# Gated DeltaNet layer on 8 cores: decay exponents from DMA-spread sums of g, and key norms from the Gram diagonal

**Profiler page.** One profiled execution on the slowest core, in us unless ns is written; L12 is line 12 of the kernel. 1 busy time (PEld: TensorE's weight loads), 2 busy tenths in 40 slices (PEclk: granted clock), 3 DMA queues, 4 the chain that ended last, 5 costly groups with the idle time before them and its releaser, 6 DMA issues. The chain is left out here.

```text
span 591.7 us, 10622 instructions; the slowest of 8 cores (587.7 to 591.7 us)
## 1 busy us (share of the span) xinstructions
PE 541.0 (91%) x4002; PEld 432.6 (73%) x4002; DVE 347.6 (59%) x690; ACT 299.0 (51%) x704; POOL 218.0 (37%) x266
## 2 busy tenths in 40 slices
PE   0489899999999899999999999999989999998992
PEld 0367778777778677888888888878777778876761
DVE  0345656556899655545425456679985543436664
ACT  4543574545656433555435444665554345547640
POOL 2255656755101520322426366720043040402730
PEclk9999899999999999999999999999999999998997
DMA  8992122626222550202011332542244322228970
GB/s 233 317 335 99 35 73 54 133 57 140 81 72 72 140 146 4 71 1 73 28 45 37 77 93 73 130 93 73 79 141 91 85 72 72 73 81 230 281 227 35
DMA packets 49203, 62.85 MB, mean 106 GB/s; under 512 B 28288, under 2 KB 36864, under 8 KB 48128
## 3 DMA queue, kind: packets, MB, share of 16 engines
q1 hardware_dynamic: 49152, 62.17, 36.7%
HBM read 55.34 MB, written 6.82 MB: 105 GB/s over the span
## 5 line engine op out<-in xcount | busy, mean ns | idle before, releaser
L1459 POOL TENSOR_TENSOR w_lo<-w_raw,w_hi 128x256 fp32r<-128x256 f32 x144 | 118.3, 853 | 230.0 <-ACT w_hi L809 227.6
L512 PE MATMUL bank<-h_lo,w_hi 128*128 128x512 f32 (+1 forms) x432 | 169.7, 398 | 0.0
L512 PE MATMUL bank<-h_hi,w_hi 128*128 128x512 f32 (+1 forms) x432 | 167.2, 392 | 1.0 <-ACT w_hi L809 1.0
L512 PE MATMUL bank<-h_hi,w_lo 128*128 128x512 f32 (+1 forms) x432 | 115.9, 391 | 0.0
L512 PEld LDWEIGHTS bank<-h_hi,w_hi 128*128 128x128 f32 x432 | 82.6, 191 | 20.8 <-issue 9.5
L512 PEld LDWEIGHTS bank<-h_lo,w_hi 128*128 128x128 f32 x432 | 82.6, 191 | 14.3 <-issue 3.3
L1082 DVE SCALAR_TENSOR_TENSOR cvv<-pre,cw,cvv 128x512 f32<-128x512 f32 x96 | 77.2, 804 | 26.9 <-ACT cvv L830 25.6
L512 PEld LDWEIGHTS bank<-h_hi,w_lo 128*128 128x128 f32 x432 | 75.5, 192 | 14.4 <-issue 1.0
L809 ACT ACTIVATE w_hi<-w_raw 128x1024 fp32r<-128x1024 f32 x48 | 50.7, 1055 | 46.1 <-PE bank L512 33.2
L1082 DVE SCALAR_TENSOR_TENSOR kc<-pre,cw,kc 128x512 f32<-128x512 f32 x48 | 43.1, 899 | 25.6 <-ACT kc L830 24.8
L822 ACT ACTIVATE pre<-bank 128x512 f32<-128x512 f32 x48 | 28.2, 588 | 21.5 <-PE bank L512 20.5
(11 more groups left out here) (226 smaller groups left out, 936.5 us busy)
## 6 DMA issues: line engine op xcount, KB each, us to landing
w_raw<-in_w_all SPq DMA_DIRECT2D x56, 512.0 KB, 4.5
v<-in_ada_mod SPq DMA_DIRECT2D x4, 1024.0 KB, 17.7
n_dram<-nv SPq DMA_DIRECT2D x16, 256.0 KB, 3.7
blk<-in_w_all SPq DMA_DIRECT2D x8, 512.0 KB, 7.4
nv<-in_x SPq DMA_DIRECT2D x4, 512.0 KB, 7.4
tx<-in_x SPq DMA_DIRECT2D x4, 512.0 KB, 12.0
kc<-in_ada_mod SPq DMA_DIRECT2D x2, 1024.0 KB, 22.9
t_dram<-blk SPq DMA_DIRECT2D x4, 512.0 KB, 3.5
```

The lines of the kernel that those rows point to most:

```text
L512: i = mm(bank[n % 2][:, 0:QCOLS] if kind == "q" else bank[n % 2][:, :], w[:, t % 2, k * P:(k + 1) * P], src[:, k, cols], start=(r == 0), s ...
L1459: i = tt(w_lo[:, n % 2, j:j + 256], w_raw[:, n % 2, j:j + 256], w_hi[:, n % 2, j:j + 256].bitcast(F32), ALU.subtract)
```

**Old kernel.**

| what | value |
|---|---|
| measured time, median of 3 | 593.23 us (593.22 to 594.76) |
| profiled execution, its own time | 593.4 us |
| its span, slowest core | 591.7 us |
| TensorE matmul busy | 541.0 us (91%) |
| VectorE busy | 347.6 us (59%) |
| ScalarE busy | 299.0 us (51%) |
| GpSimd busy | 218.0 us (37%) |
| idle TensorE before its first transpose (L565), and a second wait there | 17.3 us, 5.0 us |

**Task.**

```python
h = rms_norm(x, norm_w) * (1.0 + scale) + shift
qkv, z, b, a = split_cols(h @ w_in, ...)
q, k, v = split(silu(causal_short_conv(qkv, conv_w)))
q = l2_norm(q) * DK ** -0.5
k = l2_norm(k)                      # k * rsqrt(sum(k * k) + eps)
beta = sigmoid(b)
g = -exp(a_log) * softplus(a + dt_bias)
gc = cumsum(g, axis=-1)             # inside a chunk
decay = exp(where(incl, gc[..., :, None] - gc[..., None, :], -inf))
A = where(strict, einsum('bhnid,bhnjd->bhnij', k * beta, k) * decay, 0)
tri = A + eye                       # inverted, then a scan over the chunks
o = gated_delta_rule(...)           # uses attn = (q k^T) * decay
y = (rms_norm(o, norm_w) * silu(z)) @ w_out
x = rms_norm(x + gate * y, final_norm_w)
```

**Patch.** The decay exponents are no longer made by TensorE. The cumulative sums of g, taken from the middle of the chunk, are made once by TensorE, stored to DRAM, and read back by SyncE spread over all partitions, 256 KB for each half head. GpSimd masks each row with affine_select, and ScalarE applies Exp with the negated sum as its bias, 128 columns at a time. The sums of squares of k are taken by VectorE from the diagonal of the product of k with itself, times the identity; the transposes of k and ScalarE's squares go. The products run earlier and use four PSUM banks. The start is changed as well: row powers and scaling of x in three parts, the order of the first loads, and shorter steps for the modulation.

```diff
-TURNED = [n for n, job in enumerate(JOBS) if job[0] in "kv"]
+TURNED = [n for n, job in enumerate(JOBS) if job[0] == "v"]
-DECAY_SLOTS = ((4, 5, 7, 8, 9, 10, 11, 12), (3, 4, 6, 7, 8, 9, 11, 12))
-GRAM_SLOTS = ((5, 7, 8, 9, 11, 12, 13, 13), (4, 6, 7, 9, 10, 12, 13, 13))
+DECAY_SLOTS = ((5, 5, 7, 7, 9, 9, 11, 12), (2, 3, 5, 6, 8, 9, 11, 12))
+N_SLOTS = ((6, 8, 10, 13), (4, 7, 10, 13))
-        SIDES[_b + 3 * _i + 2].append(("turn", _b + 3 * _i))
-        SIDES[_b + 3 * _i + 3].append(("turn", _b + 3 * _i + 1))
+        for _n in range(2):
+            SIDES[_b + 3 * _i + 2 + _n].append(("gram", GH * _g + _i, _n))
+        for _n in range(2):
+            SIDES[_b + N_SLOTS[_g][_i]].append(("n", GH * _g + _i, _n))
+        GRAM_BANK = (CHAIN_Q, DECAY, CHAIN_A, GRAM)
@@ SyncE
+            def load_row(e):
+                h, half = divmod(e, 2)
+                if e == 0:
+                    sp.wait_ge(S["gc_rows_out"], 1)
+                    sp.dma_start(gc_dram, gc_rows).then_inc(S["gc_stored"], 16)
+                    sp.wait_ge(S["gc_stored"], 16)
+                wait(sp, "decay_exp", e - 1)
+                wait(sp, "merge_d", 2 * GH * (h // GH))
+                at = (h * NCH + half * HCH) * P
+                row = bass.AP(gc_dram.tensor, at, [[0, P], [P, HCH], [1, P]])
+                sp.dma_start(gc_row[e % 2], row).then_inc(row_in[e % 2], 16)
+            sp.dma_start(mod_b[:, :, :], mod_rows).then_inc(S["mod_in"], 16)
+            load_ada(0)
             load_tile(0)
-            load_ada(0)
-            sp.dma_start(mod_b[:, :, :], mod_rows).then_inc(S["mod_in"], 16)
@@ TensorE
+                pe.wait_ge(S["mid_done"], 1)
+                mm(bank[VALUES][0:HEADS * NCH, 0:P], gt, from_mid, start=True, stop=True).then_inc(S["sums_mm"], 1)
-                for i, m in enumerate((upto[:, :], after[:, :], ones[:, :])):
+                for i, m in enumerate((upto[:, :], after[:, :], ones[:, :], from_mid)):
-            def decay_exponents(h, half):
-                ...
-                mm(bank[DECAY][:, :], after[:, :], gu.rearrange("p c t -> p (c t)"), start=True, stop=True
-                   ).then_inc(S["decay_mm"], 1)
             def gram(h, half):
                 e = 2 * h + half
-                wait(pe, "n_done", e)
+                pe.wait_ge(S["silu_done"], GJ * (h // GH) + 3 * (h % GH) + half + 1)
+                ...
+                    wait(pe, "n_done", e - 3)
-                    p = mm(bank[GRAM][:, c * P:(c + 1) * P], k_c, k_c, start=True, stop=True)
+                    p = mm(bank[GRAM_BANK[e % 4]][:, c * P:(c + 1) * P], k_c, k_c, start=True, stop=True)
@@ ScalarE
-                    if kind == "k":
-                        i = go(src, src, ACT.Square, accum_out=k_ss[:, h, j:j + 1])
-                go(decays[half].rearrange("p c t -> p (c t)"), bank[DECAY][:, :], ACT.Exp).then_inc(S["decay_exp"], 1)
+                for c in range(HCH):
+                    p = go(decays[half][:, c, :], gc_row[half][:, c, :], ACT.Exp,
+                           bias=neg_gc[:, h, half * HCH + c:half * HCH + c + 1])
+                p.then_inc(S["decay_exp"], 1)
-            for t in (5, 7):
-                go(x_t[t], x_t[t], ACT.Copy, scale=xrs[:, t:t + 1]).then_inc(S["x_scaled_act"], 1)
+            go(x_t[5], x_t[5], ACT.Copy, scale=xrs[:, 5:6]).then_inc(S["x_scaled_act"], 1)
@@ VectorE
+            def square_sums(h, half):
+                e = 2 * h + half
+                dve.wait_ge(S["kk_done"], e + 1)
+                wait(dve, "kk_squares", e - 1)
+                for c in range(HCH):
+                    j = half * HCH + c
+                    i = stt(out=diag_junk[:, j, :], in0=bank[GRAM_BANK[e % 4]][:, c * P:(c + 1) * P], scalar=1.0,
+                            in1=ident[:, :], op0=ALU.mult, op1=ALU.mult, accum_out=k_ss[:, h, j:j + 1])
+                i.then_inc(S["kk_squares"], 1)
+            def scale_x(part):
+                dve.wait_ge(S["x_pow"], part + 1)
+                for t in ((0, 1, 2, 3), (4, 6), (7,))[part]:
+                    ts(x_t[t], x_t[t], xrs[:, t:t + 1], None, ALU.mult).then_inc(S["x_scaled"], 1)
@@ GpSimd
-            def mask_g(e):
-                ...
-                tt(gu, upto[:, :].unsqueeze(1).to_broadcast([P, HCH, P]),
-                   g_tab[:, h, half * HCH:(half + 1) * HCH].unsqueeze(2).to_broadcast([P, HCH, P]), ALU.mult
-                   ).then_inc(S["gu_done"], 1)
+            def mask_row(e):
+                pool.wait_ge(row_in[e % 2], 16 * (e // 2 + 1))
+                for c in range(HCH):
+                    row = gc_row[e % 2][:, c, :]
+                    i = nc.gpsimd.affine_select(out=row, in_=row, compare_op=ALU.is_ge, fill=-1e30, base=0,
+                                                pattern=[[1, P]], channel_multiplier=-1)
+                i.then_inc(S["row_masked"], 1)
```

More of the change, by code:

```diff
@@ L86 @@
         SIDES[_b + DECAY_SLOTS[_g][_n]].append(("decay", *_half))
-        SIDES[_b + GRAM_SLOTS[_g][_n]].append(("gram", *_half))
     for _n in range(16):
@@ L105 @@
     SIDES[_s].append(("values", O_ORDER[_n]))
-_RANK = dict(tables=0, exponents=0, norm=1, gate=2, gram=3, decay=4, invert=5, queries=6, spread=6, merge=7, chain=8,
+_RANK = dict(tables=0, exponents=0, norm=1, n=2, gate=2, gram=3, decay=4, invert=5, queries=6, spread=6, merge=7, chain=8,
              turn=9, values=10)
@@ L116 @@
 INVERT_PARTS = len(INVERT_STEPS) - 1
-PE_PARTS = dict(tables=1, turn=1, decay=1, gram=1, queries=2, merge=4, chain=3, values=1)
+PE_PARTS = dict(tables=1, turn=1, gram=1, queries=2, merge=4, chain=3, values=1)
 def side_parts(n):
     parts = [(side, part) for side in SIDES[n] if side[0] in PE_PARTS for part in range(PE_PARTS[side[0]])]
-    if len(parts) == 1 and parts[0][0][0] == "turn":
+    if len(parts) == 1 and parts[0][0][0] in ("turn", "gram"):
         return [(parts[0][0], 0, MM // 2)]
@@ L215, in build @@
         y_ss = sb("y_ss", [P, 2])
+        neg_gc = sb("neg_gc", [P, HEADS, NCH])
         ap, kt = scratch[:, 0, 0:GH, :], scratch[:, 0, GH:, :]
-        gu = scratch[:, 1, 0:HCH, :]
+        gc_row = [scratch[:, 1, n * HCH:(n + 1) * HCH, :] for n in range(2)]
+        gc_rows = v01[0:HEADS * NCH, 0, 0, 0:P]
+        from_mid = v01[:, 0, HCH, 0:P]
         decays = [pm[:, n].rearrange("p c w -> p (c w)").rearrange("p (c t) -> p c t", c=HCH) for n in range(2)]
@@ L226, in build @@
         blk_diag = blk[:, 1, 0:1024:BLK + 1]
+        diag_junk = blk[:, 1, :].rearrange("p (c t) -> p c t", c=NCH)
         u_blk = blk[:, :, :].rearrange("p s (c t) -> p s c t", c=NCH)
@@ L316, in build @@
             x_squared x_mean x_pow x_scaled x_scaled_act x_turned h_scaled h_scaled_dve h_masked h_done h_lo_pool h_lo_dve
-            c_wide_done mod_mm mod_turned mod_done
+            c_wide_done mod_mm mod_b_done mod_turned mod_done
             wba_split ba_mm ba_out ba_turned g_step g_exp beta_step sums_mm tables_done
             w_hi_done w_lo_done wo_lo_done w_used projected evacuated conv_step tanh_done silu_done z_used z_silu z_gated
-            turned turn_out k_step k_norm k_scalar gu_done decay_mm decay_exp dec7_done kk_done n_done
+            turned turn_out k_step k_norm k_scalar mid_done gc_rows_out gc_stored neg_gc_out row_masked decay_exp dec7_done kk_done kk_squares n_done
             n_stored blk_in base_step base_done t_stored u_stored t_zero u_zero
@@ L330, in build @@
         ada_in = [sem(f"ada_in{i}") for i in range(6)]
+        row_in = [sem(f"row_in{i}") for i in range(2)]
         t_in = [sem(f"t_in{i}") for i in range(GH)]
@@ L360, in build @@
         blk_gap = BLK * (P + 1)
+        gc_dram = nc.dram_tensor("gc_dram", (HEADS * NCH, P), F32).ap()
         n_dram = nc.dram_tensor("n_dram", (HEADS, NCH * NBLK * blk_gap), F32).ap()
@@ L464, in _ @@
                 for side in SIDES[n]:
-                    if side[0] == "gram":
+                    if side[0] == "n":
                         if side[2] == 0 and side[1] % GH > 0:
@@ L468, in _ @@
                         store_n(side[1], side[2])
+                    elif side[0] == "exponents":
+                        load_row(2 * GH * side[1])
+                    elif side[0] == "decay" and (2 * side[1] + side[2] + 1) % (2 * GH) > 0:
+                        load_row(2 * side[1] + side[2] + 1)
                     elif side[0] == "spread":
@@ L558, in turn_x @@
                 k, half = H_ORDER[n]
-                pe.wait_ge(S["x_scaled"], 2 * half + 4)
+                pe.wait_ge(S["x_scaled"], 3 * half + 4)
                 if half == 1:
-                    pe.wait_ge(S["x_scaled_act"], 2)
+                    pe.wait_ge(S["x_scaled_act"], 1)
                 if n >= 3:
@@ L580, in sum_mod @@
                 p.then_inc(S["mod_mm"], 1)
-            for n in range(3):
-                turn_x(n)
+            turn_x(0)
+            turn_x(1)
             sum_mod(0)
+            turn_x(2)
+            sum_mod(1)
             for k in range(1, KT + 1):
                 if k < KT:
```

(96 more changed lines are left out.)

**Effect.** New time over old: 1.023, so slower.

The changed kernel takes 608.93 us (median of 4 runs, 604.92 to 622.17) against 593.88 us for the kernel before in the same comparison. The ratio is 1.023, 95% interval 1.0171 to 1.0289: the change makes the kernel slower by some 14 us. The profiled execution took 604.9 us; its cores span 594.5 to 603.2 us, against 587.7 to 591.7 us before, and the median granted clock of the two dies is 0.968 and 0.969, against 0.985 and 0.989.

A forecast was written before the change was run, and what follows sets the result against it. TensorE was taken to bound the k and q slots. The sum 593.2 - 19.6 + 1 + 2 - 1.1 came near 575.5 us; with some short Gram waits on nv gone, 574.5 us, 80% between 570.5 and 581.

The forecast's parts named there:

- 2 us of new waits: Charge across the kernel for VectorE at 87% of a head and for rows coming by DMA in SyncE's order: 2 us.
- TensorE bounds the k and q slots: In the k and q slots TensorE is busy 44.32 of 45 us; what leaves its stream should leave the time.
- The removed matmuls are worth 19.6 us: On TensorE, sixteen exponent matmuls and sixteen sets of four k transposes go: 13.8 + 5.8 = 19.6 us saved.
- VectorE is too tight: VectorE gains 64 passes of 0.34 us; its 11 us a head become about 13.7, or 87%, called tight.
- The start gives back 1.1 us: At the start, one of ScalarE's two scalings of x, 2.19 us together, moves beside the other: about 1.1 us saved.
- The way to the other side: SyncE's queue waits for Exps, delaying weight tiles; eight halves at 3.7 us add 30 us, about 603 us; chance of slower 0.04.

**Why the prediction was wrong.**

The prediction was 574.5 us (570.5 to 581), faster by 19. The kernel took 608.9 us against 593.9 us before, a ratio of 1.023.

**The main cause.** The new way to the decay exponents ends in an Exp on ScalarE that waits for GpSimd's mask of the row. The mask is put in the same slot as its Exp, behind the weight parts that GpSimd makes in that slot. The Exp stands in ScalarE's order ahead of the Tanh of k, which the silu needs, and of the next evacuation. ScalarE idled 57.1 us before these Exps (23.0 us before the Exps of the old kernel, waiting for their matmul). So the silu of k came late, and TensorE waited 20.1 us for it at the Gram products: 13.5 us in slots in which the Tanh stood behind such an Exp, 6.6 us in slots in which eight passes over nv (product times decay and row scale) stood ahead of the silu on VectorE. With the Exp's wait taken away, rows still loaded and masked, the kernel took 584.6 us, a ratio to the kernel before of 0.984 in place of 1.023: some 23 us less than the changed kernel, and 9 to 10 us less than the kernel before. The wait for the silu fell to 8.9 us.

**"2 us of new waits": this is the step that failed.** The prediction charged 2 us for all new waits that the work moved off TensorE would cause. It measured about 19 us of waiting (20.1 us for the silu, against 1.3 us that the old Gram products waited for nv) and about 11 us of clock, worked out below. The prediction added up busy time per engine, found 87% on VectorE, called that tight, and gave a small charge. It never asked, slot by slot, what stood ahead of the silu in each queue. The old exponents were masked a slot or more ahead of their Exp; the new masks have no such lead. The old transposes of k came late in a slot, after 18 or 19 of the 24 projection matmuls, in ten of the sixteen halves where the new Gram product asks for the same silu after 12. So TensorE asks earlier while ScalarE delivers later. How much the earlier asking is worth by itself was not tried.

**"TensorE bounds the k and q slots": right before, not after.** It was busy 44.32 of 45 us there; after the change 34.45 of 45 us on the slowest core, and no other engine was full (VectorE 29.05 us). Most of its idle time ended with the silu of k: TensorE waited for VectorE's silu, that for ScalarE's Tanh or for VectorE's own queue, and the Tanh in the worst slots for the Exp and its mask.

**"The removed matmuls are worth 19.6 us" (16 exponents of 0.86 us, 16 times four transposes of 0.36 us): borne out in size.** With no wait of the Exp, no rows and masks, and the silu first on VectorE, TensorE was busy 521.3 us on the slowest core against 541.0 us before: 19.7 us less. The time was 580.2 us, 14.5 us under its comparison of 594.7 us, as TensorE was idle 5 us more (55.8 us in place of 50.7 us); 6.1 us of short waits for the silu are in that trace.

**The clock.** The granted clock fell from 0.985 and 0.989 (the medians of the dies) to 0.968 and 0.969. Over spans of about 590 and 600 us the missing share is 8 and 19 us, so 11 us more, as an estimate. TensorE's busy time says the same: on the slowest core it fell by 7.9 us (541.0 to 533.1) where 19.6 us of work had gone, so the work that was left took some 12 us longer. Windows of the changed kernel show how the clock follows the stalls (PE busy is the first column behind the length, PEclk the third from the end):

```profile
120.00:125.00 5.00, 5.00 (x19) 4.04 (x18) 1.51 (x11) 1.48 (x5) 1.66 (x7) 0.74 0.78 161
125.00:130.00 5.00, 5.00 (x27) 4.22 (x26) 2.13 (x4) 2.34 (x6) 2.69 (x5) 1.00 0.44 65
130.00:135.00 5.00, 1.98 (x13) 1.84 (x13) 4.93 (x16) 2.64 (x4) 3.15 (x4) 0.78 0.38 104
135.00:140.00 5.00, 5.00 (x21) 4.62 (x21) 3.29 (x12) 2.46 (x8) 2.51 (x5) 0.50 0.72 149
```

After a stretch with 1.98 us busy of 5, the next one runs at 0.50, which is 1.2 GHz in place of 2.4. The Trainium skill, "TensorE: Matmul & The Clock Gate", section "Part 1: The HAM clock gate", says that the gate is set by how busy the engine has lately been, between these two levels; the trace agrees. A core loses about 19 + 11 us this way while 19.6 us of work are gone: from 590 us to about 600 us, which is where the dies' medians lie (600.3 and 598.9 us). These are of the profiled execution, the fastest of the changed kernel (604.9 us).

**"VectorE is too tight": not its load, but its order counted.** Its 64 new passes cost about 0.21 us each from start to start, less than the 0.34 us assumed, which was the duration of an nv pass in a row and not its distance to the next. But eight nv passes now stand in one slot ahead of the silu. With rows and masks left out, putting the silu first took the kernel from 587.4 to 580.2 us; with the Exp's wait still there the same edit gave nothing (610.0 us).

**"The start gives back 1.1 us" (one of two scalings of x leaves ScalarE): true for one step, lost later.** The transpose behind the second wait at the start began at 21.9 us, not 23.4 us, yet the step behind the first projections starts at 66.9 us in both traces.

**The way to the other side that the prediction named, at about 603 us: the right size from the wrong place.** It said that SyncE waits for the Exp before it loads a row, with weight tiles queued behind. SyncE did wait 27.8 us for Exps ahead of row loads, but this hardly reached the other engines: ScalarE waited 12.2 us for weight tiles to split (12.9 us before), TensorE 2.3 us for split weights (1.0 us before), and GpSimd only 5.8 us for rows. The run that kept the row loads but let the Exp go took 584.6 us, so the transfers cost nothing that shows. Doing the Tanh ahead of the Exp gave back only 7 to 9 us (600.1 us), since ScalarE then waits in another place (38.4 us before the Tanh) with evacuations behind it. Masks a slot earlier, with all of the work kept, were not tried.

**What to carry to other kernels.**

When work is taken off the bounding engine, follow one slot through every in-order queue: what stands ahead of the result that the bounding engine asks for next, and what does that wait for? A side operation that waits on another engine must not stand ahead of the main chain in its queue unless its input was made a slot earlier. Price a long stall of TensorE at more than its length: the slower clock behind 20 us of stalls, most of them of 2 to 3 us, cost an estimated 11 us here. It is no fixed rate: with 6.1 us in waits of at most 1.5 us the clock was 0.988, as good as in the kernel before (0.985 and 0.989).

**What the runs showed of the hardware.**

- Moving a wait around in ScalarE's queue kept most of it: 57.1 us before the Exp and 13.4 us before the Tanh became 21.3 us and 38.4 us. The Trainium skill, "TensorE: Matmul & The Clock Gate", section "Architectural detail: the array is 16× 32×32, not 1× 128×128", calls ScalarE and VectorE strict first-in, first-out; the traces agree, as the Tanh whose input was ready at 92.58 us began at 94.68 us, behind the Exp that waited until 93.50 us.
- Busy time hides a half clock: from 135 to 140 us TensorE is busy 5.00 of 5 us, with 21 matmul records at a clock of 0.50, against 27 between 125 and 130 us at 1.00. The Trainium skill, "Trainium Kernel Development and Optimization", section "Performance Expectations", warns that matmul busy time is a bad metric for how close a kernel is to its limit, because matmuls are pipelined; here the clock is a second reason.
- Taking a sum over 128 columns on VectorE with an accumulator costs 0.21 us from start to start (0.28 us and 0.08 us for reading the accumulator, overlapped), where ScalarE's square with its accumulator took 0.29 us from start to start in the kernel before.
- 4 MB of row loads (16 of 256 KB, in 512 B pieces), 5.1 us each from issue to landing, ran beside the weight loads without a measurable cost (584.6 us with them, 587.4 us without).
